# Layer 1's modulation formed inside the merges of a two-layer trunk instead of in that layer's opening

### What does this kernel compute?

```python
DEPTH = 2   # D_MODEL 1024, SEQ 512, CTX_LEN 256

def layer_norm(x):
    xf = x.astype(F32)
    mu = jnp.mean(xf, -1, keepdims=True)
    var = jnp.mean(jnp.square(xf - mu), -1, keepdims=True)
    return ((xf - mu) * lax.rsqrt(var + EPS)).astype(x.dtype)

def adaln_modulate(h, mod):
    shift, scale, gate = jnp.split(mod, 3, axis=-1)
    return layer_norm(h) * (1 + scale) + shift, gate

def post_norm(h, f, g, b):
    return layer_norm(ALPHA * h + f) * g + b

def merge_branches(ys, merge_logits, w_br, w_out):
    y = jnp.stack(ys, axis=-2)
    proj = jnp.einsum('blnw,nwd->blnd', y, w_br)
    g = jax.nn.sigmoid(merge_logits.reshape(*merge_logits.shape[:-1], N_BRANCH, D_MODEL))
    return jnp.sum(g * proj, axis=-2) @ w_out

...
    for l in range(DEPTH):
        want_ctx = l < DEPTH - 1
...
        mod_lat = (jax.nn.silu(c) @ w_ada[l] + b_ada[l])[:, None, :]
        mod_ctx = jax.nn.silu(c_ctx) @ w_ada[l] + b_ada[l]
        u_c, gate_c = adaln_modulate(h_ctx, mod_ctx)
        u_x, gate_x = adaln_modulate(h_lat, mod_lat)
        pc = split_proj(u_c @ w_in[l])
        px = split_proj(u_x @ w_in[l])
...
        out_x = merge_branches((ya_x, yb_x, yc_x, yd_x), px['merge'], w_br[l], w_out[l])
        new_lat = post_norm(h_lat, gate_x * out_x, ln_g[l], ln_b[l])
...
            out_c = merge_branches((ya_c, yb_c, yc_c, yd_c), pc['merge'], w_br[l], w_out[l])
            h_ctx = post_norm(h_ctx, gate_c * out_c, ln_g[l], ln_b[l])
        h_lat = new_lat
    return h_lat
```

### What does the change do?

Layer 0 forms its own modulation in its opening as before. Layer 1's no longer passes through `raw`: its groups are given to the second and third merge of a layer (`conditioned`): groups 0 to 3 to those of layer 0, groups 4 and 5 (the gate, which is needed only at layer 1's end, and there for one condition) to those of layer 1. The weights come in tiles of 128x512 through three buffers of their own. VectorE multiplies each tile with the condition's value of each partition and adds the eight tiles up (`condition_product`), and adds the bias in one partition. TensorE sums the 128 partitions against ones: in eight matmuls with one column each, which leave the groups 0 to 3 already turned, or, for the groups 4 and 5, in one matmul with a moving operand of 512 columns (`condition_sum`). In layer 1's opening the first three pieces of `w_in` are asked for ahead of the other loads. Several semaphores of the `ab` chain are joined into three, with the same waits; that part of the diff is left out here.

```diff
@@ -153,64 +153,53 @@
         yield "put", 3, 1
         yield "u", 7, 0
         return
-    for q in range(4):
-        yield "ada", 0, q
-        if q % 2:
-            yield "sum", 3 + q // 2, 0
+    yield "sum", 3, 0
+    yield "sum", 4, 0
     yield "nrm", 3, 0
-    yield "turn", 0, 0
-    for q in range(4):
-        yield "ada", 1, q
-        if q == 1:
-            yield "sum", 5, 0
-            yield "nrm", 4, 0
-            yield "gain", 3, 0
+    yield "sum", 5, 0
+    yield "nrm", 4, 0
+    yield "gain", 3, 0
     yield "nrm", 5, 0
     yield "gain", 4, 0
     yield "stat", 0, 0
-    yield "turn", 1, 0
     for t in range(4):
         yield "tap", 0, t
-        yield "ada", 2, t
         if t == 0:
             yield "gain", 5, 0
         else:
             yield "stat", t, 0
-    yield "turn", 2, 0
     yield "blk", 0, 0
     yield "stat", 4, 0
     yield "tap", 1, 0
-    yield "ada", 3, 0
     yield "blk", 0, 1
     yield "stat", 5, 0
     yield "tap", 1, 1
-    yield "ada", 3, 1
     yield "put", 0, 0
     yield "blk", 0, 2
     yield "tap", 1, 2
-    yield "ada", 3, 2
     yield "put", 0, 1
     yield "tap", 1, 3
-    yield "ada", 3, 3
-    yield "turn", 3, 0
-    for q in range(4):
-        yield "ada", 4, q
-        if q > 1:
-            for i in range(3 * q - 6, 3 * q - 3):
-                yield "unit", i, 0
+    for i in range(NT):
+        yield "unit", i, 0
     yield "blk", 1, 0
-    for q in range(4):
-        yield "ada", 5, q
+    yield "u", 0, 0
+    yield "blk", 1, 1
+    yield "u", 1, 0
+    yield "put", 1, 0
+    yield "blk", 1, 2
+    yield "u", 2, 0
+    yield "put", 1, 1
+    for q in range(3, 8):
         yield "u", q, 0
-        if q == 0:
-            yield "blk", 1, 1
-        if q == 1:
-            yield "put", 1, 0
-            yield "blk", 1, 2
-        if q == 2:
-            yield "put", 1, 1
-    for q in range(4, 8):
-        yield "u", q, 0
+
+
+def conditioned(l, n):
+
+    if l == DEPTH - 1:
+        return ((l, 3 + n),) if 0 < n < 3 else ()
+    if l + 1 < DEPTH and 0 < n < 3:
+        return ((l + 1, 2 * n - 2), (l + 1, 2 * n - 1))
+    return ()
 
 
...
+        def conditions(a):
+
+            return (0,) if a[0] == DEPTH - 1 and a[1] >= 4 else (0, 1)
+
+        def products_before(l, n, p):
+
+            if len(conditioned(l, n)) < 2:
+                return 0
+            return (3, 3, 2, 0)[p]
...
+            def condition_loads(parts, n):
+
+                for _ in range(min(n, len(parts))):
+                    (l, a), k = parts.pop(0)
+                    x = taken[0]
+                    if x >= AD_RING:
+                        sp.wait_ge(sems["ad_used"], x - AD_RING + 1)
+                    sp.dma_start(ad_w[:, x % AD_RING, :], A["w_ada"][l, a, k // 2][:, k % 2 * 512:k % 2 * 512 + 512])\
+                        .then_inc(ad_ld[x % AD_RING], 16)
+                    taken[0] += 1
+
             def gate_loads(l, n):
 
                 stored_by(stored[0])
                 w = TOK if l == 0 else LAT
                 x = silu_ahead(l, n)
+                parts = [(g, k) for g in conditioned(l, n) for k in range(KT)]
+                condition_loads(parts, AD_RING)
                 for d in range(KT):
                     if d < WOVEN:
                         sp.dma_start(sg[:, d, 0:w], logits[l, n, d, :, 0:w]).then_inc(sg_ld[d // 4], 16)
                     pieces(1 if d >= x else 0)
+                    condition_loads(parts, 2)
+                    if d == 0 and n == l == 1:
+                        load(grow, A["b_ada"][l][:, 4 * 512:6 * 512], "ld_const")
+                    if d == 0 and 0 < n < 3 and l + 1 < DEPTH:
+                        load(mod_bias, A["b_ada"][l + 1][0:1, 1024 * (n - 1):1024 * n], "ld_const")
                 pieces(1)
+                condition_loads(parts, len(parts))
...
                 f0 = FENCES * l - 1
                 if l == 0:
                     layer_inputs(l)
+                if l:
+                    pieces(3)
                 open_loads(l)
-                pieces(3)
+                if l == 0:
+                    pieces(3)
                 fenced(f0 + 2)
...
+            def condition_sum(group):
+
+                l, a = group
+                bank = 2 * (nslot[0] % 2)
+                ln.take("ad_used", KT)
+                claim(bank)
+                if a < 4:
+                    for j in range(4):
+                        for r in range(2):
+                            last = pe.matmul(ps[:, bank, 2 * j + r:2 * j + r + 1], ad_sum[:, r, j * P:(j + 1) * P],
+                                             ones[:, 0:1], start=True, stop=True)
+                else:
+                    rs = conditions(group)
+                    for r in rs:
+                        last = pe.matmul(ps[0:2, bank, :], row_of_ones[r], ad_sum[:, r, :], start=r == 0,
+                                         stop=r == rs[-1])
+                ln.done(last, "ad_sum")
+                lend("ada_mod" if a < 4 else "ada_row", bank)
+
             def merge(l, n):
                 full = l == 0
+                waiting = list(conditioned(l, n))
                 freed["mg_sil"] = freed.get("mg_sil", 0) + silu_ahead(l, n)
                 for j in range(silu_ahead(l, n), BT):
                     project(full, "mg_sil")
                 freed["mg_sg"] = freed.get("mg_sg", 0) + WOVEN
                 project(full, "mg_sg")
+                if waiting:
+                    condition_sum(waiting.pop(0))
                 ln.take("mg_y", BT)
                 for p in range(4):
+                    if p == 3 and waiting:
+                        condition_sum(waiting.pop(0))
                     hi, lo = piece()
...
+                        if l or a >= 2:
+                            splits_due()
...
-            def merge(l, first, last=False):
+            used = [0]
+
+            def condition_product(group, k, place):
+
+                x = used[0]
+                used[0] += 1
+                dve.wait_ge(ad_ld[x % AD_RING], 16 * (x // AD_RING + 1))
+                for r in conditions(group):
+                    part, c = ad_sum[:, r, :], cs[:, k, r:r + 1]
+                    if k == 0:
+                        ins = ts(part, ad_w[:, x % AD_RING, :], c, None, ALU.mult)
+                    else:
+                        ins = stt(part, ad_w[:, x % AD_RING, :], c, part, ALU.mult, ALU.add)
+                if k == KT - 1 and group[1] < 4:
+                    dve.wait_ge(sems["ld_const"], 32 + 16 * place)
+                    step(ins)
+                    at, c0 = ad_sum[BIAS_AT:BIAS_AT + 1, :, :], group[1] % 2 * 512
+                    ins = tt(at, at, mod_bias[:, c0:c0 + 512].unsqueeze(1).broadcast_to([1, 2, 512]), ALU.add)
+                ln.step(ins, "ad_used")
+
+            def condition_end(group, place):
+
+                l, a = group
+                bank = 2 * (nslot[0] % 2)
+                ln.take("ad_sum")
+                if a >= 4:
+                    dve.wait_ge(sems["ld_const"], 32 + 16 * place)
+                    dst = grow[:, (a - 4) * 512:(a - 3) * 512]
+                    ln.step(tt(dst, ps[0:2, bank, :], dst, ALU.add), "ada_row")
+                    return
+                t = ps[:, bank, 0:8].rearrange("p (j r) -> p j r", r=2)
+                dst = mod[:, 4 * a:4 * a + 4, :]
+                if a < 2:
+                    ln.step(dve.tensor_copy(dst, t), "ada_mod")
+                else:
+                    ln.step(ts(dst, t, 1.0, None, ALU.add), "ada_mod")
+
+            def merge(l, n, last=False):
+                first = n == 0
                 w = width(l == 0)
-                ahead = silu_ahead(l, 0 if first else 1)
+                ahead = silu_ahead(l, n)
+                waiting = [[g, list(range(KT))] for g in conditioned(l, n)]
+                place = n if l == 0 else 3
+
+                def products(count):
+                    for _ in range(count):
+                        if waiting and waiting[0][1]:
+                            condition_product(waiting[0][0], waiting[0][1].pop(0), place)
+
+                def summed_up():
+                    if waiting:
+                        condition_end(waiting.pop(0)[0], place)
+
                 for j in range(BT):
                     if j >= ahead:
                         ln.skip(1)
@@ -2841,9 +2945,13 @@
                     step(tt(yv[:, 0:w], oT[:, j, 0:w], factor, ALU.mult))
                     step(dve.tensor_copy(b_hi[:, j, 0:w], yv[:, 0:w]))
                     ln.step(tt(b_lo[:, j, 0:w], yv[:, 0:w], b_hi[:, j, 0:w].bitcast(f32), ALU.subtract), "mg_y")
+                    products(2)
                 ln.skip(1)
                 nslot[0] += 1
                 for p in range(4):
+                    if p in (0, 3):
+                        summed_up()
+                    products(products_before(l, n, p))
                     ln.take("mg_sg", 2)
                     for dd in range(2):
```

(71 more changed lines are left out.)

### What does the profiler show before the change?

The page is one execution under the profiler, slowest core; times in us unless marked ns, Lnnn a source line. Parts: engine busy times, 40 slices in busy tenths (PEclk is TensorE's granted clock), DMA queues, the critical chain, the costliest instruction groups (busy, mean ns, idle before and its releaser), DMA issues.

```text
span 2761.2 us, 50245 instructions
## 1 busy us (share of the span) xinstructions
PE 2632.7 (95%) x21342; PEld 2268.3 (82%) x21342; DVE 1542.8 (56%) x2752; ACT 947.1 (34%) x1498; POOL 560.8 (20%) x232
## 2 busy tenths in 40 slices
PE   7899999999999999999999989899999999999998
PEld 1399888899999999997897538888778788888776
DVE  5755777427654443434647764668738643352656
ACT  0335333322322343224532233443343334433541
POOL 0122000120113211321023502200131132242032
PEclk9999999999999999999999999999999999999999
DMA  7421000332222112220134552100153331332033
GB/s 251 160 75 48 16 30 24 110 117 97 81 89 90 61 54 102 79 91 33 34 120 150 192 197 78 47 26 26 42 181 109 113 106 53 109 115 69 24 122 115
DMA packets 95165, 250.97 MB, mean 91 GB/s; under 512 B 11010, under 2 KB 32516, under 8 KB 94432
## 3 DMA queue, kind: packets, MB, share of 16 engines
q1 hardware_dynamic: 84170, 219.56, 23.9%
q10 hardware_dynamic: 10774, 28.19, 2.9%
HBM read 205.12 MB, written 35.26 MB: 87 GB/s over the span
## 4 chain that ended last, share of the span: by engine, by line
PE 84%; DVE 8%; ACT 3%; issue 2%; DMA 2%; SPq 0%; ACTq 0%; DVEq 0%
PE ps L1012 19%; PE ps L1014 19%; PE ps L1013 19%; PE ps L1020 6%; PE ps L1029 3%; PE ps L1041 2%; PE ps L1638 2%; PE ps L1152 2%; PE ps L1669 2%; PE ps L1652 2%; PE ps L1666 2%; PE ps L1198 1%; DVE t_gcv L2366 1%; PE ps L1106 1%; DMA t_raw<-in_w_ada 1%
## 5 line engine op out<-in xcount | busy, mean ns | idle before, releaser
L973 POOL TENSOR_TENSOR t_wlo<-t_raw,t_whi 128x1024 fp32r<-128x1024 f32 x217 | 534.1, 2462 | 2125.9 <-ACT t_whi L1775 2125.8
L1012 PE MATMUL ps<-t_u_hi,t_whi 128*128 128x384 f32 (+1 forms) x2368 | 845.5, 357 | 17.6 <-ACT t_oT L1846 6.7
L1014 PE MATMUL ps<-t_u_hi,t_wlo 128*128 128x384 f32 (+1 forms) x2368 | 825.9, 349 | 0.0
L1013 PE MATMUL ps<-t_u_lo,t_whi 128*128 128x384 f32 (+1 forms) x2368 | 825.1, 348 | 0.0
L1775 ACT ACTIVATE t_whi<-t_raw 128x1024 fp32r<-128x1024 f32 x235 | 248.3, 1057 | 773.9 <-PE ps L1014 704.7
L1012 PEld LDWEIGHTS ps<-t_u_hi,t_whi 128*128 128x128 f32 x2368 | 445.8, 188 | 52.7 <-issue 19.5
L1014 PEld LDWEIGHTS ps<-t_u_hi,t_wlo 128*128 128x128 f32 x2368 | 445.3, 188 | 23.7
L1013 PEld LDWEIGHTS ps<-t_u_lo,t_whi 128*128 128x128 f32 x2368 | 446.3, 188 | 21.0 <-issue 0.5
L1846 ACT ACTIVATE t_grp<-ps 128x256 f32<-128x256 f32 (+2 forms) x192 | 80.6, 435 | 232.5 <-PE ps L1029 134.5
L1012 PE MATMUL ps<-t_b_hi,t_whi 128*128 128x384 f32 (+1 forms) x384 | 137.7, 358 | 6.3 <-DVE t_acc L2358 3.4
L2366 DVE SCALAR_TENSOR_TENSOR t_gcv<-ps,t_par,t_gcv 128x128 f32<-128x128 f32 (+8 forms) x192 | 84.8, 494 | 98.0 <-ACT t_gcv L1846 96.2
(11 more groups left out here) (322 smaller groups left out, 3926.7 us busy)
## 6 DMA issues: line engine op xcount, KB each, us to landing
t_raw<-in_w_in SPq DMA_DIRECT2D x184, 512.0 KB, 3.6
t_raw<-in_w_ada SPq DMA_DIRECT2D x48, 512.0 KB, 4.5
t_raw<-in_w_br SPq DMA_DIRECT2D x32, 512.0 KB, 3.8
t_raw<-in_w_out SPq DMA_DIRECT2D x24, 512.0 KB, 3.8
t_sg<-gate_logits SPq DMA_DIRECT2D x28, 384.0 KB, 4.3
hs<-t_hstage ACTq DMA_DIRECT2D x20, 512.0 KB, 4.5
t_hring<-hs SPq DMA_DIRECT2D x20, 512.0 KB, 6.1
t_prob<-t_pT ACTq DMA_DIRECT2D x56, 128.0 KB, 2.1
```

The costliest lines, as they stand in the source:

```text
L973: pool.tensor_tensor(lo, raw[:, s % RAW, :], hi.bitcast(f32), ALU.subtract)\
L1012: pe.matmul(o, lh, rh, start=first, stop=False)
L1013: pe.matmul(o, lh, rl, start=False, stop=False)
L1014: return pe.matmul(o, ll, rh, start=False, stop=last)
```

### How fast was the old version?

| | us |
|---|---|
| median of 3 runs | 2761.86 |
| lowest and highest | 2759.05, 2762.22 |
| the profiled execution's own span | 2761.2 |
| TensorE busy in that span | 2632.7 (95%) |
| VectorE, ScalarE, GpSimd busy | 1542.8 (56%), 947.1 (34%), 560.8 (20%) |

### Did it help?

The kernel now needs 4.7% more time.

The kernel after took 2889.36 us (median of 4 runs, 2885.2 to 2890.33) against 2760.45 us before in the same session: a ratio of 1.0466, 95% interval 1.0451 to 1.0481. The change costs some 129 us; forecast were 2756 us and a range that ended at 2768.

The account below looks back on a forecast made before the run. The prediction took TensorE to bound the kernel (busy 95% of the span, 84% of the chain). Opening -20, sums +10 and clock +4 gave -6 us: 2756 us, between 2743 and 2768.

Parts of the forecast that it names:

- VectorE's 80 products fit beside a TensorE-bound merge: In the merges that take over the modulation: VectorE's added products fit beside TensorE's work; no time entered in the sum.
- strongest way to the other side: Opening held by VectorE, half clock stretching most bursts: only 10 us off, sums and hand-overs cost 16; 2768 us (slower: 0.19).
- The gain of the opening: Layer 1's opening: the modulation's matmuls and weight loads leave the chain of waits, a gain of 20 us before the clock.
- 30.7 us of modulation: Layer 1's opening: modulation matmuls, 23.7 us, and loads of their weights, 7.0 us, all leave the chain of waits.
- 10 to 11 to other work: Layer 1's opening: VectorE stays busy and its work keeps its order, so other work takes back 10 to 11 us.
- The clock's sign and rough size: Layer 1's opening: TensorE is idle more often, so some of six transform bursts run slower, costing 4 us.
- The sums themselves: TensorE's sums inside merges: 8 us for four groups of eight small matmuls, 2 us for two groups of 512-column rows.

### Why was the prediction wrong?

**The main cause was not in it at all.** The kernel became 129 us slower because the requests for `w_ada`'s tiles were put into the sync queue's list among those for the weight pieces, with waits for VectorE before them. That closed a ring: VectorE's products free a tile buffer, the queue asks for the next tiles and then for a weight piece, ScalarE splits the piece and only then evicts the next silu, and that silu starts VectorE's next products. A turn took 15.0 us where TensorE needs 8.3 for a gate's projection. Asking for the same tiles two steps later in the same list, and nothing else, brought the time from 2889.4 to 2792.2 us: 97 of 129 us. One step later gave 75 us, at 2814.4 us.

**The step that failed: "VectorE's 80 products fit beside a TensorE-bound merge".** The forecast put nothing against them in its sum. VectorE did have the spare time: it was busy 30 of 62 us in layer 0's second merge before and 60 of 103 after. But whether work fits depends also on what waits for its end. Here the loads did, and behind the loads the weights; the sum of the prediction had no term for the queue, though the diff showed the waits. Its strongest way to the other side (2768 us) had only a slower clock and dearer sums.

**The rest of the loss, some 30 us, is in good part that step too.** TensorE takes the first sum in its fixed place, behind the last gate projection, and VectorE is not ready there: in layer 0's second merge, with the tiles asked for two steps later, TensorE still waited 3.8 us for it, and 2.2 us more for an accumulation that stands behind products. When, on top of that, seven of eight tiles were multiplied for one of the two conditions only, the time fell by 11.8 us (2792.2 to 2780.4), and layer 0's two merges from 153.8 to 137.9 us. A kernel that forms each group from one tile of eight took 2758.5 us, with 135.6 us in these merges. Of the 22 us between these two kernels, 10 lie in layer 1's two merges, where the one-condition cut took nothing away; how they and the others divide between products, tile loads and the clock was not separated.

**The gain of the opening was set too high.** The forecast took 30.7 us of modulation off the chain, gave back 10 to 11 to other work, and so had 20 us, less 4 for the clock. The opening shrank from 97.8 to 85.9 us: 11.9, not 16. VectorE stayed busy for 64.8 us of it (68.9 before), and while its 10.1 us of waits for the modulation went, those for the filter transforms grew from 4.5 to 12.6 us.

**The clock's sign and rough size were right in the opening, and its effect in the merges was missed.** In the opening the granted clock went from 0.97 to 0.82, and three of the six transforms took 5.9, 5.4 and 5.4 us instead of 3.7: 5.6 us against the 4 taken, of which 1.7 are shown to lie on the chain of waits. In the four merges it fell from 1.00 to between 0.80 and 0.85, with TensorE now stopping in each step; with one tile of eight per group, where TensorE did not stop in layer 0's second merge, it was 1.00 there. A sum of eight columns took 3.58 us after a wait of 14.69, and 1.84 after no wait, as at the two levels of the clock. The Trainium skill, in "TensorE: Matmul & The Clock Gate", section "HAM oscillation — how this bites in real kernels", describes bursts of matmuls that start slow again after each wait for a load; these two sums agree, for a wait for VectorE.

**The sums themselves were priced well.** Forecast were 10 us for six. At full clock a sum of eight columns took 1.84 us, and one of 512 columns 1.02 us: 9.4 us for four and two. With one tile of eight, where TensorE waits for none of them, the shorter opening (11.5 us) and these sums nearly cancel: 2758.5 us against 2759.0 before. That run also says what the idea in this form could give if its products were nearly free: nothing that can be measured.

### What carries over to other kernels?

A queue that asks for loads in a fixed order passes every wait on to all that stands behind it: when a change adds requests with a wait for a consumer, follow the next request in the list to what it feeds, and see whether that leads back to the consumer. Judge moved work not by the spare time of the engine that gets it, but by who waits for its end, and at which place of a fixed program. Where all engines are part idle and the clock has fallen, read the queue's own waits, and what stands behind them in its list: here 69 us of them in one merge led to the ring. Their length alone says little: with the requests two steps later the queue still waited 42 us there for the same buffers, and the merge took 76.5 us instead of 103.2, as the next pieces had been asked for already.

### What did the runs show of the hardware?

With half of the products in layer 0's two merges taken out, a weight piece was asked for 1.3 us sooner after its silu, in all of four turns. But it took 0.1 to 1.5 us longer to arrive, so that the turns shrank by 1.2 us at most, and one, of 15.1 us, not at all. In that one a piece of 512 KB, asked for right behind two tiles of 256 KB, took 6.7 us to the start of its split, and 5.3 us where the queue had spent 0.7 us longer on the two tiles. I had not expected the loads to give back part of what the products saved; why they take longer is not shown.
